# An encoder layer on eight cores: the output projection half by half, the second last chunk finished in front, the last stores on other queues

## The chip, the cores and the metric

The kernel runs on one Trainium2 chip, on all 8 NeuronCores, each with its own share of the batch. Nothing passes between the cores. The metric is the device time of the slowest core in microseconds. A core has TensorE (matmuls), VectorE, ScalarE, GpSimd and SyncE; in the profile they are PE (PEld for its weight loads), DVE, ACT, POOL and SP. A name with a q behind it (SPq) is the engine's instruction queue, from which DMAs are issued.

## The reference

Each layer does the following on x of shape (32, 2048, 1024), float32:

```
h  = x * rsqrt(mean(x*x) + 1e-6) * pre_g
p  = h @ W_in                          # (.., 2560) = u_A | v_A | g_A | z_B | g_B, 512 each
A  = gelu(u_A) * (W_s LN(gelu(v_A)) + b_s)      # chunks of 128 positions, 4 heads
Bf = Linear_g(Re(DFT2(z_B)))                    # over the sequence and the group's 128 channels
y  = concat[A * silu(g_A), Bf * silu(g_B)] @ W_out
out = x + y * rsqrt(mean(y*y) + 1e-6) * post_g
```

The change concerns the last two lines: the product with W_out (1024 x 1024), the norm over its 1024 columns, and the sum with x.

## The kernel before, in words

A core computes 4 of the 32 batches. A batch has 2048 positions, worked on in 4 blocks of 512 for the input projection (lines 508 and 509) and in 16 chunks of 128 for the output projection (line 670). The instructions of all engines follow one list of steps, made by `steps` (lines 44 to 166): a step is a kind with a number, such as ("wf", 16 * b + p) for the output projection of chunk p of batch b, and each engine walks the list and issues what it has to do for each step. Order between engines is kept by semaphores alone: a count that one engine raises and the other waits for. PSUM has 8 banks of 128 x 512 float32, given out in turn in the order of the list.

A chunk of the output projection goes through these instructions:

- TensorE, step wf (lines 656 to 673): 16 matmuls of 128x128 by 128x512. The inner dimension has 8 parts `e`: 4 from `gu` (branch A), 4 from `sgb` (branch B). For each `e` the two halves `dh` of the 1024 output columns are computed in turn, into two banks. The count mm["wf"] rises once, behind the sixteenth.
- ScalarE, step wf (lines 769 to 779): for each half a Square with the sum along the row, into two columns of `SSY`; an ACTIVATE and an ACTIVATION_READ_ACCUMULATOR in the trace, line 778.
- VectorE, step wf (lines 932 to 943): for each half, the product of the bank with post_g into `ot` (line 942). It waits for ScalarE's Square of that half.
- GpSimd, step wf (lines 988 to 994): `SY` = the sum of both halves' columns (989), `TY` = SY + eps (991), `RY` = TY to the power -0.5 (994).
- VectorE, step wb (lines 944 to 952): out = ot * RY + x, in place in the buffer `xr` that holds the chunk of x (line 951); one instruction of 1024 columns, for the very last chunk two of 512. This is called the finish of a chunk here.
- GpSimd, step wb (lines 995 to 1001): the store. Of the very last chunk only the second half; the first half is SyncE's (line 490).

The list has wf of chunk p, then wb of chunk p - 1; so VectorE multiplies chunk p and then finishes chunk p - 1. The steps "xr" load the chunk of x through SyncE into one of six buffers, named s_he, s_ho and s_vn in the trace, as they share their memory. At its end GpSimd waits for all stores (lines 1002 to 1004). For chunks 0, 1, 4, 5, 8 and 9 of a batch two steps B, the last stage of branch B (line 653 on TensorE, 930 on VectorE), stand behind the chunk's own.

Of the kernel before, what the change touches and what calls it, by code (L numbers as in the profile page):

```python
# [11 lines left out]
ALU = mybir.AluOpType  # L12
# [5 lines left out]
D = 1024  # L18
# [25 lines left out]
def steps(NB):  # L44
# [76 lines left out]
    for b in range(NB):  # L121
        for blk in range(4):
            n = 4 * b + blk
            if n < 2:
                continue
            v, u, gb, ga, gate = (four(k, n) for k in ("v", "u", "gb", "ga", "gate"))

            m = n + 1
            at = {4: [("fold", n)]}
            if m < N:  # L130
                at[0] = [("x", 4 * m), ("x", 4 * m + 1), ("xl", 4 * m + 2), ("xl", 4 * m + 3)]
                at[5] = [("x", 4 * m + 2), ("x", 4 * m + 3)]
            loads = [("xt", m + 1), ("xl", 4 * m + 4), ("xl", 4 * m + 5)] if m + 1 < N else []
            if blk < 3:
                tasks = v + u + gb + z(n) + ga
                at[10] = [("rb", m)]
                for i in range(4):
                    at[11 + i] = [("h", 4 * m + i)]
                at[15] = loads
                if n == 2:  # L140
                    for k in range(8):
                        at.setdefault(1 + 2 * k, []).append(("wo", k))
                    at.setdefault(17, []).append(("tz", 0))
                tasks += gate
            else:
                t = [tile(b, i) for i in range(5)]
                tasks = v + u + gb[0:2] + z(n) + [("zN", b)]
                tasks += t[0] + gb[2:3] + t[1] + gb[3:4] + t[2] + ga[0:1] + t[3] + ga[1:2] + t[4] + ga[2:3] + [("B", 16 * b + g) for g in range(4)] + ga[3:4] + gate
                if m < N:
                    at[9] = [("rb", m)] + four("h", m)  # L150
                    at[15] = loads
                at[18] = [("xr", 16 * b + p) for p in range(5)]
            yield from run(tasks, at)
        yield ("xr", 16 * b + 5)
        for p in range(16):
            yield ("wf", 16 * b + p)
            if p >= 1:
                yield ("wb", 16 * b + p - 1)
                if p + 5 < 16:
                    yield ("xr", 16 * b + p + 5)  # L160

            if p < 12 and p % 4 < 2:
                q = p // 4 + 1
                yield ("B", 16 * b + 4 * q + 2 * (p % 4))
                yield ("B", 16 * b + 4 * q + 2 * (p % 4) + 1)
        yield ("wb", 16 * b + 15)
# [8 lines left out]
N_XR = 6  # L175
# [25 lines left out]
def build_program(NB):  # L201
# [30 lines left out]
    with es:  # L232
# [92 lines left out]
        ld_wo = [sem(f"ld_wo{i}") for i in range(2)]  # L325
        ld_nyq = sem("ld_nyq")
        st_out = [sem(f"st_out{i}") for i in range(N_XR)]
        st_last = sem("st_last")

        c_set, wsb_done, cst_done, wb_done, wi_done, wia_done, wz_done, wo_done, tz_done = (  # L330
            sem("c_set"), sem("wsb_done"), sem("cst_done"), sem("wb_done"), sem("wi_done"), sem("wia_done"), sem("wz_done"), sem("wo_done"), sem("tz_done"))
# [83 lines left out]
        def _(h):  # L415
            h.dma_start(out=preg, in_=preg_h[:, :]).then_inc(ld_preg, 16)
            for kind, o in order:
# [59 lines left out]
                elif kind == "xr":  # L477
# [8 lines left out]
                        d._wait_ge(mm["gate"], 16 * b + 12 + 4 * (s - 4))  # L486
                    d.then_inc(ld_xr[s], 16)
            o = 16 * NB - 1
            i = out_chunk(15)
            h.dma_start(out=out_h[NB - 1, i * 128:(i + 1) * 128, 0:512], in_=xr[15 % N_XR][:, 0:512])._wait_ge(fin_done, o + 1).then_inc(st_last, 16)  # L490

        @block.tensor
        def _(h):
# [18 lines left out]
            for kind, o in order:  # L512
# [143 lines left out]
                elif kind == "wf":  # L656
                    b, i = divmod(o, 16)
                    if o == 0:
                        h.wait_ge(wo_done, 8)

                    if i % 8 == 0:
                        h.wait_ge(gate_done, 16 * b + 8 + i)
                    bank_free(kind, o, 0)
                    bank_free(kind, o, 1)
                    c = out_chunk(i)
                    ts = slice(c * 128, (c + 1) * 128)
                    for e in range(8):
                        lhsT = gu[:, e, ts] if e < 4 else sgb[:, e - 4, ts]
                        for dh in range(2):
                            m = h.matmul(pM[bank[kind, o, dh]][:], lhsT=lhsT, rhs=wo[:, e, dh * 512:(dh + 1) * 512], start=e == 0, stop=e == 7)  # L670
                            if e == 0 and dh == 0 and i % 4 == 0:
                                m._wait_ge(bo_done, 16 * b + i + 4)
                    m.then_inc(mm["wf"], 1)
                elif kind == "const":
                    h.wait_ge(ld_wsT, 16)
                    for var in range(2):
                        bank_free("R", var)
                        h.matmul(pM[bank["R", var, 0]][:], lhsT=ones, rhs=wsT_f[:, var, :], start=True, stop=True).then_inc(mm["R"], 1)

        @block.scalar  # L680
        def _(h):
            for kind, o in order:
# [39 lines left out]
                elif kind == "u":  # L722
# [3 lines left out]
                        h.wait_ge(mm["R"], 2)  # L726
                        h.wait_ge(wb_done, 4)
                    if b >= 1 and blk == 0 and e == 0:
                        h.wait_ge(mm["wf"], 16 * b)
                    h.activation(out=gu[:, e, blk * 512:(blk + 1) * 512], in_=pM[bank[kind, o, 0]][:], func=AF.Gelu  # L730
                                 )._wait_ge(mm["u"], o + 1).then_inc(gu_done, 1)
                elif kind == "v":
# [36 lines left out]
                elif kind == "wf":  # L769
                    for dh in range(2):  # L770
                        j = 2 * o + dh
                        if j >= 2:
                            h.wait_ge(sqy_done, j - 1)
                        if o >= 8 and dh == 0:
                            h.wait_ge(sy_done, o - 7)
                        if o % 16 == 0 and dh == 0:
                            h.wait_ge(vn_done, 16 * (o // 16) + 16)
                        h.activation(out=gv[j % 2][:], in_=pM[bank[kind, o, dh]][:], func=AF.Square, scale=1.0 / 32.0, accum_out=col(SSY, 2, o, dh)  # L778
                                     )._wait_ge(mm["wf"], o + 1).then_inc(sqy_done, 1)

        @block.vector
        def _(h):
# [172 lines left out]
        def _(h):  # L955
# [5 lines left out]
            for kind, o in order:  # L961
# [24 lines left out]
                elif kind == "tz":  # L986
                    h.memset(T[:, :, :, 0:1], 0.0)._wait_ge(wo_done, 8).then_inc(tz_done, 1)
                elif kind == "wf":
                    h.tensor_tensor(out=col(SY, 1, o), in0=col(SSY, 2, o, 0), in1=col(SSY, 2, o, 1), op=ALU.add
                                    )._wait_ge(sqy_done, 2 * o + 2).then_inc(sy_done, 1)  # L990
                    h.tensor_tensor(out=col(TY, 1, o), in0=col(SY, 1, o), in1=c_eps, op=ALU.add)._wait_ge(sy_done, o + 1).then_inc(ty_done, 1)
                    if o >= 8:
                        h.wait_ge(fin_done, o - 7)
                    h.tensor_tensor(out=col(RY, 1, o), in0=col(TY, 1, o), in1=c_mh, op=ALU.pow)._wait_ge(ty_done, o + 1).then_inc(ry_done, 1)
                elif kind == "wb":
                    b, p = divmod(o, 16)
                    s, i = p % N_XR, out_chunk(p)
                    if o < 16 * NB - 1:
                        h.dma_start(out=out_h[b, i * 128:(i + 1) * 128, :], in_=xr[s])._wait_ge(fin_done, o + 1).then_inc(st_out[s], 16)
                    else:  # L1000
                        h.dma_start(out=out_h[b, i * 128:(i + 1) * 128, 512:D], in_=xr[s][:, 512:D])._wait_ge(fin_done, o + 2).then_inc(st_out[s], 16)
            for s in range(N_XR):
                h.wait_ge(st_out[s], 16 * XR_PER_BATCH[s] * NB)
            h.wait_ge(st_last, 16)
    return nc


# [100 lines left out]
```

## Time and profile before

| | |
|---|---|
| median of 3 runs | 890.5 us (889.99 to 890.79) |
| profiled execution, its own time | 889.2 us |
| its span, slowest core (core 5) | 887.7 us |
| spans of the eight cores | 879.6 to 887.7 us |
| PE busy | 828.0 us, 93% |
| DVE, ACT, POOL busy | 575.9, 379.8, 263.9 us |
| line 670, output projection | 1024 matmuls |

The profile is one execution, taken on the slowest core. Its span runs from the first to the last instruction; the execution's own time holds the start and the end around it as well. A busy share over the whole span is an average over stages; what ends last in a stage is read from the chain of waits and from the timeline. Matmuls overlap in the pipeline, so the time of one (379 ns) is not the distance from one to the next; that is read from a piece with its count. Times are in us from the span's start.

### The profile page before, as it was taken

Reading aid. Unit: us, or ns where it says so; the run is one execution under the profiler, and the core shown is the slowest. Engines: PE = TensorE matmul, PEld = TensorE weight load, DVE = VectorE, ACT = ScalarE, POOL = GpSimd, SP = SyncE. Lnnn points to the kernel's source line nnn. Section 1 sums busy time; section 2 is a strip of 40 time slices with the busy share of each in tenths; the row PEclk is TensorE's granted clock in tenths of the full one; section 3 lists DMA queues with packets and bytes.
Section 4 is the critical chain, followed back from the end, with each engine's and each line's share of the span. In section 5 each row is a group of like instructions: output and inputs, shape, how many; then the busy total and the mean of one; then the engine's idle time right before and its main releaser. Section 6 shows DMA issues by size and latency. Waiting matters only on the chain.

```text
span 887.7 us, 13277 instructions; the slowest of 8 cores (879.6 to 887.7 us)
## 1 busy us (share of the span) xinstructions
PE 828.0 (93%) x4336; PEld 418.6 (47%) x4336; DVE 575.9 (65%) x857; ACT 379.8 (43%) x761; POOL 263.9 (30%) x515
## 2 busy tenths in 40 slices
PE   4989898798999999998999999998999999998993
PEld 1445554354444464464444464464444554554441
DVE  1557475578876546569886546568886545648884
ACT  3344337632335645632336545532336456342331
POOL 0013203312443422402443332312444223202343
PEclk9899999999999999999999999999999999998997
DMA  8857557371783542472783641562684642004584
GB/s 241 280 174 227 185 167 217 111 261 52 259 280 116 173 143 78 160 229 80 245 278 120 189 143 58 180 187 99 212 301 151 191 115 77 1 2 141 170 278 169
DMA packets 44130, 149.51 MB, mean 168 GB/s; under 512 B 5440, under 2 KB 5728, under 8 KB 43936
## 3 DMA queue, kind: packets, MB, share of 16 engines
q1 hardware_dynamic: 34912, 115.37, 42.8%
q0 software_dynamic: 9152, 33.30, 9.3%
q8 instruction: 37, 0.61, 0.3%
q14 instruction: 29, 0.24, 0.1%
HBM read 115.06 MB, written 33.55 MB: 167 GB/s over the span
## 4 chain that ended last, share of the span: by engine, by line
PE 80%; DVE 6%; issue 6%; DMA 3%; POOL 2%; ACT 1%; SPq 1%; DVEq 0%; ACTq 0%; POOLq 0%
PE p_M L509 32%; PE p_M L670 25%; PE p_M L508 11%; PE p_M L589 5%; PE p_M L653 2%; DMA s_E<-identf 1%; PE p_M L606 1%; DMA s_T<-w_out 1%; DVE s_T L925 1%; DVE s_T L920 1%; PE p_M L541 1%; DVE s_T L919 1%; DVE s_E L897 1%; PE p_M L564 1%; PE p_M L574 1%
## 5 line engine op out<-in xcount | busy, mean ns | idle before, releaser
L509 PE MATMUL p_M<-s_H,s_wi 128*128 128x512 bf16 x1536 | 353.0, 385 | 1.4 <-DVE s_H L850 1.4
L509 PEld LDWEIGHTS p_M<-s_H,s_wi 128*128 128x128 bf16 x1536 | 150.4, 98 | 185.5 <-issue 9.7
L985 POOL TENSOR_TENSOR s_gu<-s_gu,s_sga 128x512 bf16<-128x512 bf16 x64 | 75.0, 1172 | 253.8 <-ACT s_sga L745 253.8
L778 ACT ACTIVATE s_gv<-p_M 128x512 f32<-128x512 f32 x128 | 75.2, 593 | 156.4 <-PE p_M L670 156.4
L670 PE MATMUL p_M<-s_wo,s_sgb 128*128 128x512 bf16 x512 | 121.0, 379 | 0.0
L670 PE MATMUL p_M<-s_wo,s_gu 128*128 128x512 bf16 x512 | 120.9, 379 | 0.0
L508 PE MATMUL p_M<-s_wi,s_H 128*128 128x512 bf16 x512 | 113.4, 379 | 4.5 <-ACT s_sga L745 3.4
L942 DVE TENSOR_TENSOR s_zt<-p_M,s_postg 128x512 f32<-128x512 f32 x128 | 82.4, 686 | 39.0 <-ACT s_gv L778 37.3
L850 DVE TENSOR_TENSOR s_H<-s_xt,p_M 128x1024 bf16<-128x1024 f32 x64 | 73.9, 1219 | 46.5 <-PE p_M L564 40.5
L880 DVE SCALAR_TENSOR_TENSOR p_M<-p_M,s_cols,s_cst 128x512 f32<-128x512 f32 x64 | 48.1, 751 | 73.1 <-PE p_M L606 73.0
L745 ACT ACTIVATE s_sga<-p_M 128x512 bf16<-128x512 f32 x64 | 38.2, 597 | 98.4 <-PE p_M L509 98.2
L508 PEld LDWEIGHTS p_M<-s_wi,s_H 128*128 128x128 bf16 x512 | 49.6, 98 | 63.0 <-issue 5.6
L670 PEld LDWEIGHTS p_M<-s_wo,s_sgb 128*128 128x128 bf16 x512 | 50.1, 98 | 60.4
L670 PEld LDWEIGHTS p_M<-s_wo,s_gu 128*128 128x128 bf16 x512 | 49.9, 98 | 59.6
L794 DVE TENSOR_SCALAR s_vn<-s_gv,s_stt 128x512 bf16<-128x512 f32 x64 | 35.8, 559 | 59.2 <-POOL s_stt L980 59.2
L737 ACT ACTIVATE s_gv<-p_M 128x512 f32<-128x512 f32 x64 | 37.7, 594 | 67.6 <-DVE s_vn L794 48.7
L740 ACT ACTIVATE s_sgb<-p_M 128x512 bf16<-128x512 f32 x64 | 37.6, 598 | 61.0 <-PE p_M L509 60.9
L977 POOL TENSOR_TENSOR s_stt<-s_stt,s_cols 128x1 f32<-128x1 f32 x64 | 12.1, 190 | 170.9 <-DVE s_stt L788 170.7
L687 ACT ACTIVATE s_xs<-s_xs 128x1024 f32<-128x1024 f32 x56 | 58.8, 1056 | 3.6 <-DMA s_xs<-x 3.3
L787 DVE BATCH_NORM_STATS2 s_stt<-s_gv 128x6 f32<-128x512 f32 x64 | 43.9, 686 | 9.0 <-ACT s_gv L737 9.0
L885 DVE TENSOR_TENSOR s_gu<-p_M,s_gu 128x512 bf16<-128x512 f32 x64 | 44.2, 691 | 7.6 <-POOL s_gu L985 5.4
L930 DVE SCALAR_TENSOR_TENSOR s_sgb<-p_M,s_cols,s_sgb 128x512 bf16<-128x512 f32 x64 | 44.6, 744 | 2.2 <-PE p_M L653 2.2
(99 smaller groups left out, 880.9 us busy)
## 6 DMA issues: line engine op xcount, KB each, us to landing
s_xt<-xT SPq DMA_DIRECT2D x64, 512.0 KB, 7.0
s_xs<-x SPq DMA_DIRECT2D x56, 512.0 KB, 7.6
s_he<-x SPq DMA_DIRECT2D x24, 512.0 KB, 5.5
s_ho<-x SPq DMA_DIRECT2D x24, 512.0 KB, 5.8
out<-s_he POOLq DMA_DIRECT2D x24, 512.0 KB, 3.9
out<-s_ho POOLq DMA_DIRECT2D x23, 512.0 KB, 5.7
s_vn<-x SPq DMA_DIRECT2D x16, 512.0 KB, 5.1
out<-s_vn POOLq DMA_DIRECT2D x16, 512.0 KB, 5.3
```

What stands on the lines that cost most here:

```text
L508: return h.matmul(pm[:], lhsT=Hn[:, k, t0:t0 + 128], rhs=wi[:, k, c0:c0 + 512], start=k == 0, stop=k == 7)
L509: return h.matmul(pm[:].rearrange("p (a c) -> p a c", a=2), lhsT=wi[:, k, c0 + 128 * j:c0 + 128 * (j + 1)], rhs=halves(Hn[:, k, :]), start ...
L589: m = h.matmul(pz[:, :, part], lhsT=f[:, k, cols_], rhs=wiz[:, k, :, part], start=k == 0, stop=k == 7)
L670: m = h.matmul(pM[bank[kind, o, dh]][:], lhsT=lhsT, rhs=wo[:, e, dh * 512:(dh + 1) * 512], start=e == 0, stop=e == 7)
L687: h.activation(out=xs[s][:], in_=xs[s][:], func=AF.Square, scale=1.0 / 32.0, accum_out=col(SSX, 1, o))._wait_ge(ld_x[s], 16 * (o // 2 - 3) ...
L778: h.activation(out=gv[j % 2][:], in_=pM[bank[kind, o, dh]][:], func=AF.Square, scale=1.0 / 32.0, accum_out=col(SSY, 2, o, dh))._wait_ge(mm ...
L850: h.tensor_tensor(out=out, in0=in0, in1=in1, op=ALU.mult)._wait_ge(ld_xt[i], 16 * (n + 1)).then_inc(h_done, 1)
L880: h.scalar_tensor_tensor(out=p2, in0=p2, scalar=lng[:, hh:hh + 1], in1=cb, op0=ALU.mult, op1=ALU.add)._wait_ge(mm["gate"], o + 1).then_inc ...
L885: h.tensor_tensor(out=gus, in0=pm[:].rearrange("p (i f c) -> p i f c", i=2, f=2), in1=gus, op=ALU.mult)._wait_ge(gate1_done, o + 1).then_i ...
L930: h.scalar_tensor_tensor(out=sg, in0=pM[bank[kind, o, 0]][:].rearrange("p (k c) -> p k c", k=2), scalar=bfc[:, g:g + 1], in1=sg, op0=ALU.a ...
L942: h.tensor_tensor(out=ot[o % 2][:, cs], in0=pM[bank[kind, o, dh]][:], in1=postg[:, cs], op=ALU.mult)._wait_ge(sqy_done, 2 * o + dh + 1).th ...
L985: h.tensor_tensor(out=gus, in0=gus, in1=sga[o % 2][:], op=ALU.mult)._wait_ge(sga_done, o + 1).then_inc(gm_done, 1)
```

## The change

Four things are done.

1. TensorE computes all 8 parts of half 0, then all 8 of half 1, and raises mm["wf"] after each. The waits on that count are scaled to it.
2. GpSimd's two additions are rearranged: SY = half 0's column + eps, TY = SY + half 1's column. ScalarE's guard on reusing the columns waits for TY in place of SY.
3. In the last batch the step wb of chunk 14 stands ahead of wf of chunk 15 in the list.
4. The store of chunk 14 of the last batch goes from GpSimd's queue to SyncE's, and the store of the second half of chunk 15 from GpSimd's to ScalarE's.

```
@@ steps @@
         for p in range(16):
+            if p == 15 and b == NB - 1:
+                yield ("wb", 16 * b + 14)
             yield ("wf", 16 * b + p)
-            if p >= 1:
+            if p >= 1 and (p < 15 or b < NB - 1):
                 yield ("wb", 16 * b + p - 1)
@@ sync @@
             o = 16 * NB - 1
+            i = out_chunk(14)
+            h.dma_start(out=out_h[NB - 1, i * 128:(i + 1) * 128, :], in_=xr[14 % N_XR])._wait_ge(fin_done, o).then_inc(st_last[2], 16)
             i = out_chunk(15)
-            h.dma_start(out=out_h[NB - 1, i * 128:(i + 1) * 128, 0:512], in_=xr[15 % N_XR][:, 0:512])._wait_ge(fin_done, o + 1).then_inc(st_last, 16)
+            h.dma_start(out=out_h[NB - 1, i * 128:(i + 1) * 128, 0:512], in_=xr[15 % N_XR][:, 0:512])._wait_ge(fin_done, o + 1).then_inc(st_last[0], 16)
@@ tensor @@
-                    for e in range(8):
-                        lhsT = gu[:, e, ts] if e < 4 else sgb[:, e - 4, ts]
-                        for dh in range(2):
+                    for dh in range(2):
+                        for e in range(8):
+                            lhsT = gu[:, e, ts] if e < 4 else sgb[:, e - 4, ts]
                             m = h.matmul(pM[bank[kind, o, dh]][:], lhsT=lhsT, rhs=wo[:, e, dh * 512:(dh + 1) * 512], start=e == 0, stop=e == 7)
...
-                    m.then_inc(mm["wf"], 1)
+                        m.then_inc(mm["wf"], 1)
@@ scalar @@
-                        h.wait_ge(mm["wf"], 16 * b)
+                        h.wait_ge(mm["wf"], 32 * b)
...
-                            h.wait_ge(sy_done, o - 7)
+                            h.wait_ge(ty_done, o - 7)
...
-                                     )._wait_ge(mm["wf"], o + 1).then_inc(sqy_done, 1)
+                                     )._wait_ge(mm["wf"], 2 * o + dh + 1).then_inc(sqy_done, 1)
+
+            o = 16 * NB - 1
+            s, i = 15 % N_XR, out_chunk(15)
+            h.dma_start(out=out_h[NB - 1, i * 128:(i + 1) * 128, 512:D], in_=xr[s][:, 512:D])._wait_ge(fin_done, o + 2).then_inc(st_last[1], 16)
@@ gpsimd @@
-                    h.tensor_tensor(out=col(SY, 1, o), in0=col(SSY, 2, o, 0), in1=col(SSY, 2, o, 1), op=ALU.add
-                                    )._wait_ge(sqy_done, 2 * o + 2).then_inc(sy_done, 1)
-                    h.tensor_tensor(out=col(TY, 1, o), in0=col(SY, 1, o), in1=c_eps, op=ALU.add)._wait_ge(sy_done, o + 1).then_inc(ty_done, 1)
+                    h.tensor_tensor(out=col(SY, 1, o), in0=col(SSY, 2, o, 0), in1=c_eps, op=ALU.add
+                                    )._wait_ge(sqy_done, 2 * o + 1).then_inc(sy_done, 1)
+                    h.wait_ge(sy_done, o + 1)
+                    h.tensor_tensor(out=col(TY, 1, o), in0=col(SY, 1, o), in1=col(SSY, 2, o, 1), op=ALU.add)._wait_ge(sqy_done, 2 * o + 2).then_inc(ty_done, 1)
...
-                    if o < 16 * NB - 1:
+                    if o < 16 * NB - 2:
                         h.dma_start(out=out_h[b, i * 128:(i + 1) * 128, :], in_=xr[s])._wait_ge(fin_done, o + 1).then_inc(st_out[s], 16)
-                    else:
-                        h.dma_start(out=out_h[b, i * 128:(i + 1) * 128, 512:D], in_=xr[s][:, 512:D])._wait_ge(fin_done, o + 2).then_inc(st_out[s], 16)
```

TensorE, the last chunk before; p_M2 and p_M3 are its two banks:

```order
L670 MATMUL p_M2<-s_wo,s_gu 128x512
L670 MATMUL p_M3<-s_wo,s_gu 128x512
L670 MATMUL p_M2<-s_wo,s_gu 128x512
L670 MATMUL p_M3<-s_wo,s_gu 128x512
L670 MATMUL p_M2<-s_wo,s_gu 128x512
L670 MATMUL p_M3<-s_wo,s_gu 128x512
```

and the last two chunks now:

```order
L674 MATMUL p_M0<-s_wo,s_gu 128x512 x4
L674 MATMUL p_M0<-s_wo,s_sgb 128x512 x4
L674 MATMUL p_M1<-s_wo,s_gu 128x512 x4
L674 MATMUL p_M1<-s_wo,s_sgb 128x512 x4
L674 MATMUL p_M2<-s_wo,s_gu 128x512 x4
L674 MATMUL p_M2<-s_wo,s_sgb 128x512 x4
L674 MATMUL p_M3<-s_wo,s_gu 128x512 x4
L674 MATMUL p_M3<-s_wo,s_sgb 128x512 x4
```

The 16 matmuls of a chunk are the same; each bank now gets its eight in a row.

VectorE, the end of the program before (942 the multiplications, 951 the finishes; the banks p_M2 and p_M3 are chunk 15's):

```order
L942 TENSOR_TENSOR s_zt<-p_M1,s_postg 128x512 [waits sqy_done]
L951 SCALAR_TENSOR_TENSOR s_he<-s_zt,s_stt,s_he 128x1024 [waits yg_done,ry_done,ld_xr1]
L942 TENSOR_TENSOR s_zt<-p_M2,s_postg 128x512 [waits fin_done,sqy_done]
L942 TENSOR_TENSOR s_zt<-p_M3,s_postg 128x512 [waits sqy_done]
L951 SCALAR_TENSOR_TENSOR s_ho<-s_zt,s_stt,s_ho 128x1024 [waits yg_done,ry_done,ld_xr2]
L951 SCALAR_TENSOR_TENSOR s_ho<-s_zt,s_stt,s_ho 128x512 [waits yg_done,ry_done,ld_xr3]
L951 SCALAR_TENSOR_TENSOR s_ho<-s_zt,s_stt,s_ho 128x512
```

and now:

```order
L950 TENSOR_TENSOR s_zt<-p_M1,s_postg 128x512 [waits sqy_done]
L959 SCALAR_TENSOR_TENSOR s_he<-s_zt,s_stt,s_he 128x1024 [waits yg_done,ry_done,ld_xr1]
L959 SCALAR_TENSOR_TENSOR s_ho<-s_zt,s_stt,s_ho 128x1024 [waits yg_done,ry_done,ld_xr2]
L950 TENSOR_TENSOR s_zt<-p_M2,s_postg 128x512 [waits fin_done,sqy_done]
L950 TENSOR_TENSOR s_zt<-p_M3,s_postg 128x512 [waits sqy_done]
L959 SCALAR_TENSOR_TENSOR s_ho<-s_zt,s_stt,s_ho 128x512 [waits yg_done,ry_done,ld_xr3]
L959 SCALAR_TENSOR_TENSOR s_ho<-s_zt,s_stt,s_ho 128x512
```

The finish of chunk 14 (the one with ld_xr2) has moved ahead of chunk 15's two multiplications.

## Rows read from the trace of the kernel before

**Rows 1.** List of cores: span, mean granted TensorE clock.
```profile
core 5: 887.7 us, clock 0.982
core 7: 879.6 us, clock 0.985
```

**Rows 2.** The page, core 5: busy time, its share of the span, instructions.
```profile
PE 828.0 (93%) x4336; PEld 418.6 (47%) x4336; DVE 575.9 (65%) x857; ACT 379.8 (43%) x761; POOL 263.9 (30%) x515
```

**Rows 3.** The page: one of line 670's two groups, count, busy, mean ns, idle ahead.
```profile
L670 PE MATMUL p_M<-s_wo,s_gu 128*128 128x512 bf16 x512 | 120.9, 379 | 0.0
```

**Rows 4.** Chain of waits in time order, core 5: start, length, piece, count.
```profile
758.29 6.99 PE p_M L509 x32
...
766.17 6.91 PE p_M L508 x32
...
853.29 20.73 PE p_M L670 x96
```

**Rows 5.** Timeline, core 5, PE and ACT: start, length, instructions.
```profile
872.12 1.89 PE L670 MATMUL p_M<-s_wo,s_sgb 128*128 128x512 bf16 x8
...
874.05 0.60 ACT L778 ACTIVATE s_gv<-p_M 128x512 f32<-128x512 f32 x1 [2.19 <-PE p_M L670]
874.63 0.59 ACT L778 ACTIVATE s_gv<-p_M 128x512 f32<-128x512 f32 x1
875.11 0.20 ACT L778 ACTIVATION_READ_ACCUMULATOR s_gv<-p_M 128x1 f32 x1
```

**Rows 6.** Timeline, core 5, POOL.
```profile
869.03 0.56 POOL L994 TENSOR_TENSOR s_stt<-s_stt,s_cols 128x1 f32<-128x1 f32 x1
...
872.57 1.65 POOL L994 TENSOR_TENSOR s_stt<-s_stt,s_cols 128x1 f32<-128x1 f32 x1 [0.17 <-POOL s_stt L991]
...
875.40 0.18 POOL L989 TENSOR_TENSOR s_stt<-s_stt 128x1 f32<-128x1 f32 x1 [0.63 <-ACT s_gv L778]
...
875.93 0.56 POOL L994 TENSOR_TENSOR s_stt<-s_stt,s_cols 128x1 f32<-128x1 f32 x1
...
878.88 0.54 POOL L1001 DMA_DIRECT2D out<-s_ho  x1 [0.74 <-DVE s_ho L951]
```

**Rows 7.** Timeline, core 5, DVE.
```profile
869.07 1.27 DVE L951 SCALAR_TENSOR_TENSOR s_he<-s_zt,s_stt,s_he 128x1024 f32<-128x1024 f32 x1
...
872.52 1.27 DVE L951 SCALAR_TENSOR_TENSOR s_he<-s_zt,s_stt,s_he 128x1024 f32<-128x1024 f32 x1
874.77 1.29 DVE L942 TENSOR_TENSOR s_zt<-p_M,s_postg 128x512 f32<-128x512 f32 x2 [0.97 <-ACT s_gv L778]
875.97 2.60 DVE L951 SCALAR_TENSOR_TENSOR s_ho<-s_zt,s_stt,s_ho 128x1024 f32<-128x1024 f32 x3
877.17 1.41 DVE L951 SCALAR_TENSOR_TENSOR s_ho<-s_zt,s_stt,s_ho 128x512 f32<-128x512 f32 x2
```

**Rows 8.** SP's store; issues (KB, us to landing); windows (last: clock, DMA share, GB/s).
```profile
877.94 0.35 SPq L490 DMA_DIRECT2D out<-s_ho  x1
...
out<-s_ho SPq DMA_DIRECT2D x1, 256.0 KB, 3.2
out<-s_ho POOLq DMA_DIRECT2D x1, 256.0 KB, 3.0
s_cols<-preg_col SPq DMA_DIRECT2D x1, 4.0 KB, 1.8
...
879.00:879.50 0.50, 0.00 (x0) 0.00 (x0) 0.00 (x0) 0.00 (x0) 0.42 (x1) 0.50 1.04 426
...
882.00:887.70 5.70, 0.00 (x0) 0.00 (x0) 0.00 (x0) 0.00 (x0) 0.00 (x0) 0.50 0.00 0
```

**Rows 9.** Core 5's chain and window (last: clock, DMA share, GB/s); core 7's chain.
```profile
811.50 3.41 PE p_M L509 x8
812.00:815.00 3.00, 3.00 (x10) 1.17 (x9) 0.98 (x2) 0.05 (x1) 0.00 (x0) 0.50 0.00 0
...
805.46 1.75 PE p_M L509 x8
```

More of the change, by code:

```diff
@@ L327, in build_program @@
         st_out = [sem(f"st_out{i}") for i in range(N_XR)]
-        st_last = sem("st_last")
+        st_last = [sem(f"st_last{i}") for i in range(3)]
         c_set, wsb_done, cst_done, wb_done, wi_done, wia_done, wz_done, wo_done, tz_done = (
@@ L997, in _ @@
                     s, i = p % N_XR, out_chunk(p)
-                    if o < 16 * NB - 1:
+                    if o < 16 * NB - 2:
                         h.dma_start(out=out_h[b, i * 128:(i + 1) * 128, :], in_=xr[s])._wait_ge(fin_done, o + 1).then_inc(st_out[s], 16)
-                    else:
-                        h.dma_start(out=out_h[b, i * 128:(i + 1) * 128, 512:D], in_=xr[s][:, 512:D])._wait_ge(fin_done, o + 2).then_inc(st_out[s], 16)
             for s in range(N_XR):
-                h.wait_ge(st_out[s], 16 * XR_PER_BATCH[s] * NB)
-            h.wait_ge(st_last, 16)
+                h.wait_ge(st_out[s], 16 * (XR_PER_BATCH[s] * NB - (s in (14 % N_XR, 15 % N_XR))))
+            for s in st_last:
+                h.wait_ge(s, 16)
     return nc
```

## The prediction

> **What bounds the kernel now.** I read the list of cores first [rows 1]: the slowest, core 5, spans 887.7 us, the quickest 879.6, though all run the same program. Then the page: TensorE is busy for 93% of the span [rows 2]. The output projection (line 670, 1024 matmuls in two equal groups, one of them shown) has no idle time ahead of it [rows 3], and the chain in order of time ends in 96 of its matmuls without a gap, 20.73 us [rows 4]. So within the four output projections nothing that ScalarE, VectorE or GpSimd does earlier can be worth anything: TensorE doesn't wait for them. What is left is the time behind the last matmul. On core 5 that matmul ends at 872.12 + 1.89 = 874.01 [rows 5], and the span at 887.7: 13.7 us, of which the last 5.7 or so have neither an instruction nor a transfer [rows 8].
>
> The tail, step by step, from the timeline. ScalarE squares half 0 of chunk 15 (the sixteenth of the batch) at 874.05, half 1 at 874.63, whose sum is read out by 875.11 + 0.20 = 875.31, 0.68 after its start; so half 0's sum is there at 874.73 [rows 5]. Both halves start only after all 16 matmuls, as there is one count for the chunk. GpSimd makes its first addition at 875.40, 0.09 after that, the second, and takes the power from 875.93 to 876.49 [rows 6]. VectorE multiplies the halves from 874.77 (1.29 us for two), then finishes chunk 14 from 875.97, and only then, from 877.17 to 878.58, the two halves of chunk 15 [rows 7]. Their factor had been ready at 876.49: VectorE's queue is late, by 0.7 us for the first half. GpSimd issues the last store at 878.88, 0.30 after VectorE's end, and it lands 3.0 later, at 881.9 [rows 6, 8]. 5.8 us from there to the span's end are the program's way out.
>
> **The change, part by part.**
> *Halves one after the other.* The same 1024 matmuls, each with its own weight load as before; 64 more signals. Their pace before is 20.73 / 96 = 0.2159 us; lines 508 and 509, which already fill one bank with eight matmuls in a row, run at 6.91 / 32 = 0.2159 and 6.99 / 32 = 0.2184 [rows 4]. Bounds: nothing, or 1024 x 0.0025 = 2.6 us. I take nothing: line 508's operands are contiguous like line 670's, and line 509's are two pieces of a wider row. A gain is excluded, since the pace can't be better than that of all dense stretches shown.
> Half 0 of each chunk is complete 8 x 0.216 = 1.73 us earlier. In the stage this is spent on waiting; after the last chunk it takes one Square, one multiplication and one addition off the tail. Half 1's Square then begins at 874.05 in place of 874.63, and its sum is there at 874.73.
>
> *GpSimd's additions.* The first (half 0 + eps) no longer waits for half 1; the second waits for half 1 and for the first, the power behind them. At the end: second addition 0.09 after the sum, as the first has now, 874.82; power one half of 875.93 - 875.40 later, 0.27: 875.09 to 875.65 where it was 876.49. What is queued behind the new wait on GpSimd is the power and, for other chunks, the store of the chunk before, which wait for VectorE anyway. ScalarE's Square now waits for the second addition of eight chunks ago, long done.
>
> *Chunk 14 in front.* VectorE's order becomes: both multiplications of 14, finish 13, finish 14, both multiplications of 15, finish 15 in halves. Chunk 14's matmuls end at 874.01 - 3.46 = 870.55, its half 1 is multiplied at 870.55 + 0.76 = 871.31 (as 874.01 to 874.77), and each multiplication holds VectorE for 0.60 ((875.97 - 874.77) / 2, [rows 7]), each whole finish for 1.20 (875.97 to 877.17). So finish 13 at 871.91, finish 14 at 873.11, multiplications of 15 at 874.31 and 874.91 (half 1 could go at 874.77: 0.14 lost, and hidden, as the power ends later), free at 875.5. The power of chunk 14 runs at 871.63 to 872.19, in time for 873.11. The halves of chunk 15 then begin with the power's end, near 875.70, and end 1.41 later, at 877.11. It was 878.58: **1.47 us gained on VectorE**. What is late next is the power, not VectorE.
>
> *The stores.* Chunk 14 leaves SyncE at about 874.4 and is gone when the halves come; before, it was issued behind VectorE's 877.17 and shared the engines with them (from 879.0 to 879.5 all 16 were full, [rows 8]). Half 0 goes from SyncE at 876.4. Half 1 goes from ScalarE, which has nothing else to do. SyncE started its store at 877.94, 0.02 after the first half's end (877.17 + 0.75, [rows 7, 8]), GpSimd 0.30 after the second's: 0.27 saved. From issue to landing the rows have 3.2 us (SyncE, 256 KB beside 512 KB), 3.0 (GpSimd, 256 KB) and 1.8 (SyncE, 4 KB) [rows 8]. Half 1 alone moves 256 KB in 0.6 (426 GB/s in the same rows), so 1.8 + 0.6 = 2.4 at the least, 3.2 at the most. ScalarE's queue has no row at all; I take SyncE's and 2.7, between the ends and nearer to neither: 0.3 saved, bounds +0.6 and -0.2.
> The Trainium skill (DMA: Bandwidth & Descriptors, Rules for kernel authors) speaks against this part: spreading DMAs over the issuing engines only saves the issue, as all run on the same 16 engines. The rows so far agree (3.2 against 3.0 us). By the rule the store part would bring its 0.27 alone.
>
> Sum on the profiled execution: 1.47 + 0.27 + 0.3 = 2.0 us; last landing 877.14 + 2.7 = 879.8, span 885.7. That execution took 889.2 us for its span of 887.7, so 887.2 after the change. The median of the runs is 890.5, 1.3 above it: **888.5 us**. With the bounds of the store (2.4 to 3.2) the gain is 1.5 to 2.3.
>
> **The rivals.**
> *GpSimd is held up by VectorE (B).* For it: the power of chunk 14 started at 872.57, just after VectorE's finish (872.52 to 873.80), and took 1.65 us; the one at 869.03, started 0.04 ahead of such a finish, took 0.56 [rows 6, 7]. Before, nobody waited for it. Now finish 14 stands behind that power, and finishes 13 and 14 run back to back from 871.91 to 874.4, with GpSimd's store of 13 and the first addition of 15 in them. By my times the power of 14 starts 0.28 ahead of finish 13, and the power of 15 (875.09) meets only multiplications that read PSUM, beside which the additions ran at their usual 0.18. Against me is that the first addition can be held to 874.4 + 0.4 = 874.8, on the edge of the second's 874.82. If a power pays the 1.65 - 0.56 = 1.09 on the path, the gain falls to 0.9: 889.6 us.
> The Trainium skill (SBUF — State Buffer, SBUF: two separate sides) has this as a rule: VectorE with two SBUF inputs and GpSimd exclude each other for a whole instruction, and the first one wins. The 1.65 us row agrees; a power already running at 869.03 did not hold VectorE up (1.27), which the rule's other half would have it do. By that other half finish 13 would start at 872.19, with the power's end, and the last halves 0.1 later than summed above: 888.6 in place of 888.5.
>
> *The pace falls (C), the case on the slower side.* If eight matmuls in a row into one bank run like line 509, 2.6 us come on top in the four stages: 888.5 + 2.6 = 891.1, slower by 0.6. It decides from 2.0 / 1024 = 2.0 ns a matmul. For it: line 509 [rows 4]. Against: line 508, in the same rows.
>
> *The clock of the slowest core (D).* Ahead of the last output projection core 5 was granted 0.50 of its clock (1.2 of 2.4 GHz) from 812 to 815, and its eight matmuls of line 509 took 3.41 us; core 7's, at the same place in the program, took 1.75 [rows 9]. The change touches none of this, but the time is that of the unluckiest of 8 cores. Eight matmuls more at the lower level on it are 1.66 us, and I take that as the bad case: 890.2.
>
> *The change doesn't do what it says (E):* the way out is counted from something else than the last landing (then only the order of stores matters), or ScalarE's first DMA of the whole program is slow. A landing that takes 1.5 longer than the 2.7 taken, as I bound a cold queue by half of a whole store, gives 890.0. Nothing in the rows speaks for either: the last landing is followed by nothing that is timed [rows 8].
>
> **How the numbers follow.** Likeliest (A) 0.60, 888.5, its own range 887.6 to 889.3; B 0.14, 889.6; C 0.06, 891.1; D at its bad case 0.12, 890.2; E 0.08, 890.0. The range that leaves 2 in 10 out, with the 0.8 us that the runs of before spread over (889.99 to 890.79) on both sides of A: 887.0 to 890.2. 0.2% of 890.5 is 1.8 us, about what a measurement of this kernel can tell from no change. A's gain of 2.0 with bounds 1.5 to 2.3 and that spread on top passes it in some five sixths of its cases, and D's lucky side adds little: faster 0.54. Slower by over 1.8 needs C with bad luck or a slow first DMA: 0.05. The rest, 0.41, is within.
>
> **What would show it.** Right: from the last matmul to the span's end 11.7 us instead of 13.7; line 674 at 0.216 us a matmul, with no idle time before it; on VectorE two finishes of 1024 columns back to back ahead of the last two multiplications, the last half ending 3.1 us after the last matmul (now 4.6); the last power starting 1.1 us after it; the last store 0.05 us behind VectorE, landing 2.4 to 3.2 later. Wrong: a power of 1.6 us among the last two, a pace over 0.217, a gap ahead of line 674, a landing on ScalarE's queue over 3.2, or a remainder behind the last landing that differs from 5.8 us.

## The result, and the profile after

The changed kernel takes 887.55 us (median of 6 runs) where the kernel before takes 890.81 (6 runs); their ratio is 0.9957, 95% interval 0.9940 to 0.9973. Two later series of the same comparison gave 0.9963 (0.9935 to 0.9992) and 0.9979 (0.9960 to 0.9997). The mean of the three, 0.9966, is 3.0 us. The forecast was a gain of 2.0 us, 888.5. The median lies in its range (887.0 to 890.2), but by the ratio the gain is 3.8 us (2.4 to 5.3), and the 2.0 lie outside that interval: the sign was right, the size too small. The two later intervals are wide enough to hold 2.0 as well; that it was too small is read from the tail below. In some executions of either kernel the cores of one die, or of both, were granted less of the clock and took up to 1030 us, and the ratios leave those executions out (but see e1).

The page of the changed kernel, from its slowest core, core 7: its first line, and one of the two groups of the output projection, now line 674.

```profile
span 885.8 us, 13343 instructions; the slowest of 8 cores (881.8 to 885.8 us)
...
L674 PE MATMUL p_M<-s_wo,s_gu 128*128 128x512 bf16 x512 | 131.4, 379 | 0.0
```

The chain of waits on that core, in order of time (start, length, piece, count); it answers to [rows 4]:

```profile
854.28 13.83 PE p_M L674 x64
```

13.83 / 64 = 0.2161 us a matmul, the old pace, and nothing idle ahead of them, as in [rows 3]. (The group's busy sum has grown from 120.9 to 131.4 without the stage being longer. Matmuls overlap, and a run of 8 in the timeline lasts 1.89 us [rows 5] while two runs of 4 last 2 x 1.03: the overlap is counted again at each change between the two groups, and there are now twice as many changes.) In the trace's records each of the four output projections lasts 57.63 us from its first to its last matmul on all eight cores, in both kernels. So the stage gained and lost nothing.

The tail, core 7, from the timeline: last matmuls, then ScalarE, GpSimd, VectorE and the three stores. It answers to [rows 5 to 8].

```profile
873.97 1.03 PE L674 MATMUL p_M<-s_wo,s_sgb 128*128 128x512 bf16 x4
...
873.31 0.60 ACT L782 ACTIVATE s_gv<-p_M 128x512 f32<-128x512 f32 x1 [1.04 <-PE p_M L674]
875.04 0.60 ACT L782 ACTIVATE s_gv<-p_M 128x512 f32<-128x512 f32 x1 [1.04 <-PE p_M L674]
875.53 0.20 ACT L782 ACTIVATION_READ_ACCUMULATOR s_gv<-p_M 128x1 f32 x1
...
872.62 0.56 POOL L1003 TENSOR_TENSOR s_stt<-s_stt,s_cols 128x1 f32<-128x1 f32 x1
874.49 0.59 POOL L1008 DMA_DIRECT2D out<-s_he  x1 [1.31 <-DVE s_he L959]
875.10 0.33 POOL L997 TENSOR_TENSOR s_stt<-s_stt,s_cols 128x1 f32<-128x1 f32 x1
875.80 0.19 POOL L1000 TENSOR_TENSOR s_stt<-s_stt 128x1 f32<-128x1 f32 x1 [0.37 <-ACT s_gv L782]
876.07 0.56 POOL L1003 TENSOR_TENSOR s_stt<-s_stt,s_cols 128x1 f32<-128x1 f32 x1
...
872.91 1.27 DVE L959 SCALAR_TENSOR_TENSOR s_he<-s_zt,s_stt,s_he 128x1024 f32<-128x1024 f32 x1
874.11 1.28 DVE L959 SCALAR_TENSOR_TENSOR s_ho<-s_zt,s_stt,s_ho 128x1024 f32<-128x1024 f32 x1
875.30 1.28 DVE L950 TENSOR_TENSOR s_zt<-p_M,s_postg 128x512 f32<-128x512 f32 x2
876.82 1.41 DVE L959 SCALAR_TENSOR_TENSOR s_ho<-s_zt,s_stt,s_ho 128x512 f32<-128x512 f32 x2 [0.24 <-POOL s_stt L1003]
...
875.41 0.35 SPq L492 DMA_DIRECT2D out<-s_ho  x1
877.60 0.34 SPq L494 DMA_DIRECT2D out<-s_ho  x1
878.27 0.38 ACTq L787 DMA_DIRECT2D out<-s_ho  x1
```

The last matmul ends at 873.97 + 1.03 = 875.00. From there: the second Square at 0.04, the last power from 1.07 to 1.63, the last two finishes from 1.82 to 3.23, the last store's issue at 3.27. The bracket in the last row of VectorE says that VectorE is now idle for 0.24 until the power is there; before, the power was there 0.68 ahead of VectorE [rows 6, 7]. And these are the issues (KB, us to landing) and two windows (last three numbers: granted clock, DMA share, GB/s):

```profile
out<-s_ho SPq DMA_DIRECT2D x1, 512.0 KB, 3.3
out<-s_ho SPq DMA_DIRECT2D x1, 256.0 KB, 2.0
out<-s_ho ACTq DMA_DIRECT2D x1, 256.0 KB, 2.1
...
878.50:879.00 0.50, 0.00 (x0) 0.00 (x0) 0.00 (x0) 0.00 (x0) 0.00 (x0) 1.00 1.01 393
880.50:885.80 5.30, 0.00 (x0) 0.00 (x0) 0.00 (x0) 0.00 (x0) 0.00 (x0) 0.50 0.00 0
```

The last store lands at 878.27 + 2.1 = 880.4, and the span ends 5.5 later. From the last matmul to the end it is 885.83 - 875.00 = 10.83 us, where it was 13.67 on core 5 before. The trace's records, which have one digit more than the rows on issues, divide it so:

| us | before (core 5) | after (core 7) | gained | forecast |
|---|---|---|---|---|
| last matmul to VectorE's end | 4.57 | 3.24 | 1.33 | 1.47 |
| VectorE's end to the last issue | 0.30 | 0.03 | 0.27 | 0.27 |
| issue to landing | 3.03 | 2.08 | 0.96 | 0.3 |
| landing to the span's end | 5.77 | 5.49 | 0.28 | 0 |
| sum | 13.67 | 10.84 | 2.84 | 2.04 |

### The profile page after: what moved, and what is told of

Read it like the earlier page. It is cut to its first block, busy times and chain, and to the rows that moved or that the text cites. A ratio compares the mean times of both kernels' runs of the same rounds, so it can differ in the third digit from the quotient of the medians.

```text
span 885.8 us, 13343 instructions; the slowest of 8 cores (881.8 to 885.8 us)
## 1 busy us (share of the span) xinstructions
PE 829.5 (94%) x4336; PEld 419.1 (47%) x4336; DVE 579.2 (65%) x857; ACT 387.9 (44%) x761; POOL 262.5 (30%) x513
## 4 chain that ended last, share of the span: by engine, by line
PE 81%; DVE 6%; issue 5%; DMA 3%; POOL 1%; ACT 1%; SPq 1%; DVEq 0%; ACTq 0%; POOLq 0%
PE p_M L513 33%; PE p_M L674 24%; PE p_M L512 11%; PE p_M L593 5%; PE p_M L657 2%; DMA s_T<-w_out 1%; DMA s_E<-identf 1%; PE p_M L610 1%; DVE s_T L933 1%; DVE s_T L928 1%; PE p_M L545 1%; DVE s_T L927 1%; DVE s_E L905 1%; PE p_M L568 1%; PE p_M L578 1%
## 5 line engine op out<-in xcount | busy, mean ns | idle before, releaser
L674 PE MATMUL p_M<-s_wo,s_sgb 128*128 128x512 bf16 x512 | 131.4, 379 | 0.0
L674 PE MATMUL p_M<-s_wo,s_gu 128*128 128x512 bf16 x512 | 131.4, 379 | 0.0
L950 DVE TENSOR_TENSOR s_zt<-p_M,s_postg 128x512 f32<-128x512 f32 x128 | 87.6, 689 | 32.5 <-ACT s_gv L782 27.1
```

Source lines behind the costliest of these rows:

```text
L950: h.tensor_tensor(out=ot[o % 2][:, cs], in0=pM[bank[kind, o, dh]][:], in1=postg[:, cs], op=ALU.mult)._wait_ge(sqy_done, 2 * o + dh + 1).th ...
```

## The experiments

The tail, from the last matmul's end to the span's end, repeats from core to core within 0.25 us (in e3 within 0.42), while whole spans differ by far more, and with the granted clock: in one trace of the changed kernel (e13) core 0 spans 890.8 us at 0.976 and core 1 881.0 at 0.987, with tails of 10.80 and 10.83. So the verdicts rest on the tail. The table has times from the last matmul's end, as medians over the eight cores of each trace's records. Of e5 to e8 there is one execution each (889.3, 891.8, 890.1 and 891.3 us; the kernel before took 891.4 beside them), so only their tails can be used.

| kernel | VectorE's end | last issue | span's end |
|---|---|---|---|
| before | 4.57 | 4.87 | 13.69 |
| changed, three traces | 3.24 | 3.27 | 10.96, 10.83, 10.84 |
| e1 halves only | 3.97 | 4.27 | 13.08 |
| e2 chunk 14 in front only | 5.21 | 5.51 | 13.60 |
| e3 stores only | 4.56 | 4.60 | 12.72 |
| e5 changed, old stores | 3.99 | 4.28 | 12.40 |
| e6 changed, last half on GpSimd | 3.24 | 3.53 | 11.44 |
| e7 changed, last half on SyncE | 3.24 | 3.27 | 10.82 |
| e8 changed, chunk 14 not in front | 3.97 | 4.00 | 12.09 |
| e9 changed, final waits on SyncE | 3.24 | 3.27 | 7.02 |
| e11 before, final waits on SyncE | 4.56 | 4.86 | 10.94 |

**The changed kernel twice more: is there a gain outside the tail?** No edit.

> The changed kernel once more. Theory T: all that the change does lies behind the last matmul: from its end to the span's end 10.84 us on every core (profile of the changed kernel) where it was 13.67 (before), so 2.8 us of the 890.8, a ratio of 0.9968; the rest of the first measured ratio, 0.9957, is which clock the slowest core was granted. Rival R1: the body got faster too, by about 1 us: then the ratio stays near 0.9957 and the four output projections take less than the 57.634 us from first to last matmul start that both kernels show.

> The changed kernel once more, on the chip of the two others, for their ratios. Theory T: tail 10.84, ratio 0.9968; mean span of the cores of undisturbed dies 2.8 us under that of the kernel before. Rival R1: 3.8 us under it, ratio 0.9957.

Measured: ratios 0.9963 and 0.9979, median tails 10.83 and 10.84 (single cores 10.79 to 10.98; in the first trace 10.83 to 11.05, so not 10.84 on every core), the output projections 57.63 us. In the mean span of all cores of a series, the luck of the slowest one averages out. Taken over the dies whose four cores were all granted more than 0.97, it falls from 885.19 to 882.25 in the series of e4 and from 886.75 to 884.08 in that of e13: 2.9 +- 0.3 and 2.7 +- 0.4 us (standard errors, each core counted by itself). The same comparison, each within its own series, gives 6.7 us for e9, 2.6 for e11, 1.2 for e3, 0.8 for e1 and 0.3 the other way for e2 (+- 0.3 to 0.4 each), and so follows the tails of the table. Theory T stands, and R1 falls. The tail's 2.8 us lie inside the first ratio's interval (2.4 to 5.3). That the rest of its 3.8 is the clock of the slowest cores is likely from this, but was not shown for that series.

**e1: half by half alone.** The kernel before with these parts of the change:

```
+                    for dh in range(2):
+                        for e in range(8):
...
+                        m.then_inc(mm["wf"], 1)
+                    h.tensor_tensor(out=col(SY, 1, o), in0=col(SSY, 2, o, 0), in1=c_eps, op=ALU.add
```

> The kernel before with parts 1 and 2 alone (half by half, GpSimd's additions rearranged); order of chunk 14 and all stores as before. Theory T: VectorE has finish 14 between the multiplications and the last halves, so of the 1.73 us that half 0 is early only one multiplication, 0.6 us, is saved: last half ends 3.98 us after the last matmul (4.57 before), span end 13.1 after it (13.67). Rival R2 (the power is what ended last before): the power starts 0.84 earlier, so 0.84 is saved: 12.8.

Measured: VectorE's end at 3.97, tail 13.08, as T says; R2 (12.8) falls. Its ratio, 1.0084 with an interval of 1.0016 to 1.0152, points the other way. It rests on three executions, and in two of them two cores spanned 899 to 901 us at a granted clock of 0.95. The profile is one of these two: on cores 0 and 1 the first of the four output projections lasted 67.9 and 67.7 us, where it and the others lasted 57.63 everywhere else. So this ratio says nothing of the change, and the verdict is by the tail. Only 0.60 of the 1.73 us come through: VectorE's order still has the 1.20 us of chunk 14 between.

**e2: chunk 14 in front alone.**

```
+            if p == 15 and b == NB - 1:
+                yield ("wb", 16 * b + 14)
             yield ("wf", 16 * b + p)
-            if p >= 1:
+            if p >= 1 and (p < 15 or b < NB - 1):
```

> The kernel before with part 3 alone: chunk 14 finished ahead of chunk 15's multiplications; GpSimd's store of 14 thereby stands ahead of its additions for chunk 15. Theory T: that store waits for VectorE's finish of 14 and takes 0.59, so the power of 15 starts 2.4 to 3.0 us after the last matmul (1.92 before) and the last half ends 4.4 to 5.0 after it (4.57): no gain, tail 13.5 to 14.1. Rival R3 (the queue of VectorE alone counts, as the prediction had it for this part): the last half ends at 4.1, tail 13.2.

Measured: VectorE's end at 5.21, 0.6 later than before and 0.2 later than T's range; tail 13.60, ratio 0.9999 (0.9963 to 1.0036): nothing gained, and R3 (13.2) falls. Core 4's timeline, GpSimd and VectorE (951 is line 953 here, the power 996, the store 1001); the last matmul ends at 874.27:

```profile
872.78 1.28 DVE L953 SCALAR_TENSOR_TENSOR s_he<-s_zt,s_stt,s_he 128x1024 f32<-128x1024 f32 x1
872.84 1.64 POOL L996 TENSOR_TENSOR s_stt<-s_stt,s_cols 128x1 f32<-128x1 f32 x1 [0.17 <-POOL s_stt L993]
874.65 1.28 DVE L953 SCALAR_TENSOR_TENSOR s_ho<-s_zt,s_stt,s_ho 128x1024 f32<-128x1024 f32 x1 [0.59 <-POOL s_stt L996]
...
876.24 0.53 POOL L1001 DMA_DIRECT2D out<-s_ho  x1 [1.20 <-DVE s_ho L953]
876.78 0.21 POOL L991 TENSOR_TENSOR s_stt<-s_stt 128x1 f32<-128x1 f32 x1
877.34 0.56 POOL L996 TENSOR_TENSOR s_stt<-s_stt,s_cols 128x1 f32<-128x1 f32 x1
878.07 1.41 DVE L953 SCALAR_TENSOR_TENSOR s_ho<-s_zt,s_stt,s_ho 128x512 f32<-128x512 f32 x2 [0.94 <-POOL s_stt L996]
```

Two things are to be seen. The power of chunk 14 begins 0.06 us behind a finish of VectorE and takes 1.64 instead of 0.56, and here VectorE waits for it (0.59). That is rival B's mechanism on the path: the Trainium skill (SBUF — State Buffer, Who interferes with whom) has it that a VectorE instruction with two SBUF inputs contends with a GpSimd one that reads SBUF, and the trace agrees. And the store of chunk 14 (876.24) now stands between GpSimd and its additions for chunk 15, whose sums are ready by then: the power is late, and VectorE waits another 0.94. Yet the last store, issued 0.64 later than before, finds nothing in its way and lands 2.3 after its issue, not 3.0:

```profile
out<-s_ho SPq DMA_DIRECT2D x1, 256.0 KB, 2.0
out<-s_ho POOLq DMA_DIRECT2D x1, 256.0 KB, 2.3
```

**e3: the stores alone.**

```
+            h.dma_start(out=out_h[NB - 1, i * 128:(i + 1) * 128, :], in_=xr[14 % N_XR])._wait_ge(fin_done, o).then_inc(st_last[2], 16)
...
+            h.dma_start(out=out_h[NB - 1, i * 128:(i + 1) * 128, 512:D], in_=xr[s][:, 512:D])._wait_ge(fin_done, o + 2).then_inc(st_last[1], 16)
```

> The kernel before with part 4 alone: chunk 14's store on SyncE's queue, the last half's on ScalarE's. Theory T: what a landing takes is set by the transfers that are under way with it. Here 1 MB leaves from about 4.5 us after the last matmul, 2.5 us at 426 GB/s, so the last landing is at 7.4 (7.9 before), 2.8 us from its issue at 4.6; tail 12.9. Rival R4: ScalarE's queue is quicker in itself than GpSimd's: 2.1 us from issue to landing as in the changed kernel (3.0 on GpSimd's before), landing at 6.7, tail 12.2.

Measured: tail 12.72, ratio 0.9976 (0.9949 to 1.0002), between T and R4 and nearer to T. The issues of its slowest core:

```profile
out<-s_ho SPq DMA_DIRECT2D x1, 512.0 KB, 2.7
out<-s_ho SPq DMA_DIRECT2D x1, 256.0 KB, 2.7
out<-s_ho ACTq DMA_DIRECT2D x1, 256.0 KB, 2.6
```

On ScalarE's queue a landing took 2.6 with 768 KB ahead of it and 2.1 in the changed kernel. T had the transfers start at 4.5; the records show the first packet at 4.07 to 4.12, 0.8 behind SyncE's issue. R4 falls with the 2.6; T was right in kind and 0.2 too high.

**e5: the changed kernel with the old stores.**

```
-                    if o < 16 * NB - 2:
+                    if o < 16 * NB - 1:
```

and the last half's store back on GpSimd.

> The changed kernel with the three last stores as before (chunk 14 and the last half on GpSimd, half 0 on SyncE). Theory T: GpSimd's store of 14 stands ahead of its additions of 15, waits for finish 14 (0.4 us after the last matmul) and takes 0.3 + 0.6; the power of 15 then starts at 1.8 in place of 1.07, the last half ends at 3.9 in place of 3.23, and the span 12.4 to 12.6 after the last matmul. Rival R5 (the stores bring only their own issue and transfer): last half at 3.23, issue at 3.53, landing 3.0 later, 5.8 to the end: but for a late power, 12.3 with no later half.

Measured: VectorE's end 3.99 (T 3.9), tail 12.40 (T 12.4 to 12.6). R5 had a tail of 12.3, but with VectorE's end at 3.23: it falls by that, not by the tail. GpSimd and VectorE of its slowest core, whose last matmul ends at 875.39:

```profile
876.07 0.53 POOL L1002 DMA_DIRECT2D out<-s_ho  x1 [0.61 <-DVE s_ho L953]
876.62 0.20 POOL L991 TENSOR_TENSOR s_stt<-s_stt,s_cols 128x1 f32<-128x1 f32 x1
877.23 0.56 POOL L997 TENSOR_TENSOR s_stt<-s_stt,s_cols 128x1 f32<-128x1 f32 x1
877.96 1.41 DVE L953 SCALAR_TENSOR_TENSOR s_ho<-s_zt,s_stt,s_ho 128x512 f32<-128x512 f32 x2 [0.99 <-POOL s_stt L997]
```

The power is at 1.84 (877.23), not at 1.07: GpSimd's store of chunk 14 is in front of it. So the store's move to SyncE is worth 0.75 us on VectorE's side, apart from all transfers.

**e6, e7: does the queue of the last half matter?** The changed kernel with that one store on GpSimd (e6) or on SyncE behind half 0 (e7).

```
         @block.scalar
-            h.dma_start(out=out_h[NB - 1, i * 128:(i + 1) * 128, 512:D], in_=xr[s][:, 512:D])._wait_ge(fin_done, o + 2).then_inc(st_last[1], 16)
         @block.gpsimd (e6), @block.sync (e7)
+            h.dma_start(out=out_h[NB - 1, i * 128:(i + 1) * 128, 512:D], in_=xr[s][:, 512:D])._wait_ge(fin_done, o + 2).then_inc(st_last[1], 16)
```

> The changed kernel with only the very last half's store on GpSimd's queue in place of ScalarE's; chunk 14 and half 0 stay on SyncE's. Theory T (a landing takes what is under way beside it): issue at 3.53 after the last matmul, 0.3 later than on ScalarE, landing 2.1 to 2.4 after it, as nothing is in its way; tail 11.3 to 11.5 (10.84). Rival R4 (GpSimd's queue is slower in itself): landing 3.0 after the issue, as in the kernel before; tail 12.0 to 12.3.

> The changed kernel with all three last stores on SyncE's queue. Theory T: SyncE is free again 0.35 us after half 0's issue, ahead of half 1, and the transfers use the same engines; tail 10.8 to 11.0, as in the changed kernel. Rival R6 (a second hardware queue lets the last half overtake): 0.3 to 0.6 later, 11.2 to 11.4.

Measured: e6 11.44, e7 10.82. The last store of e6 and both halves of e7:

```profile
out<-s_ho POOLq DMA_DIRECT2D x1, 256.0 KB, 2.3
```

```profile
out<-s_ho SPq DMA_DIRECT2D x2, 256.0 KB, 2.0
```

With nothing in the way 256 KB land 2.3 after GpSimd's issue and 2.0 to 2.1 after SyncE's or ScalarE's. In the records the first packet moves 0.85 us after the issue on SyncE's and ScalarE's queues and 1.2 after it on GpSimd's. R4 (3.0 on GpSimd) and R6 fall. ScalarE's queue itself brings nothing, as SyncE's does as well. Of e6's 0.6 us, nearly 0.3 are the later issue, 0.25 the landing, and 0.1 is behind it.

**e8: the changed kernel without chunk 14 in front.**

```
-            if p == 15 and b == NB - 1:
-                yield ("wb", 16 * b + 14)
             yield ("wf", 16 * b + p)
-            if p >= 1 and (p < 15 or b < NB - 1):
+            if p >= 1:
```

> The changed kernel without part 3: chunk 14 is finished behind chunk 15's multiplications. VectorE's last half ends at 3.98 us after the last matmul (3.23). Theory T: chunk 14's store leaves SyncE only at 2.7, and 1 MB needs 2.5 to 2.8 us from 3.5 on; last landing near 6.6, tail 12.0: VectorE's 0.75 is worth 1.2 through the transfers. Rival R7 (only VectorE's delay counts): tail 10.84 + 0.75 = 11.6.

Measured: VectorE's end 3.97, tail 12.09: T (12.0), and R7 (11.6) falls. The last half lands 2.6 after its issue:

```profile
out<-s_ho ACTq DMA_DIRECT2D x1, 256.0 KB, 2.6
```

VectorE is 0.73 later and the span 1.2: the rest is chunk 14's 512 KB, which now leave just ahead of the halves. Part 3 alone brought nothing (e2) and is worth 1.2 us here, where the store of chunk 14 is not on the engine that makes the factor.

**e9, e11: what the last 5.5 us are.** The final waits for all stores move from GpSimd to SyncE, in the changed kernel (e9) and in the one before (e11).

```
         @block.sync
+            for s in range(N_XR):
+                h.wait_ge(st_out[s], ...)
+            for s in st_last:
+                h.wait_ge(s, 16)
...
         @block.gpsimd
-            for s in range(N_XR):
-                h.wait_ge(st_out[s], ...)
-            for s in st_last:
-                h.wait_ge(s, 16)
```

> The changed kernel with the final waits for all stores on SyncE in place of GpSimd; nothing else moved. Theory T: the 5.1 us between GpSimd's last wait and the span's end are GpSimd's own way out, a piece of constant length that begins when its last instruction is through, whatever the stores do. GpSimd is then through with the power at 1.63 us after the last matmul, its way out ends at 6.8 to 7.0, beside the tail, and SyncE sees the last landing at 5.4: tail 6.8 to 7.3 (10.84), a ratio to the kernel before of 0.992 to 0.993. Rival R8: the way out begins when all engines are through, or hangs on the last landing: tail 10.8 as before, ratio 0.9965.

> The kernel before with the final waits on SyncE in place of GpSimd. Theory T: GpSimd's last instruction is the store of the last half, through at 5.4 after the last matmul, so its way out of 5.3 ends at 10.7 to 10.9: tail 10.8 (13.67), the same gain as the whole change brings, ratio 0.9968. Rival R8: tail 13.7, ratio 1.000.

Measured: e9 tail 7.02, ratio to the kernel before 0.9926 (0.9900 to 0.9952), 6.6 us; e11 tail 10.94 (T 10.8), ratio 0.9969 (0.9947 to 0.9992). T in both; R8 falls. Slowest core of e9, its span, its last matmuls, GpSimd's last instruction, the last store and a window:

```profile
span 882.4 us, 13343 instructions; the slowest of 8 cores (877.3 to 882.4 us)
...
874.36 1.03 PE L678 MATMUL p_M<-s_wo,s_sgb 128*128 128x512 bf16 x4
876.46 0.56 POOL L1007 TENSOR_TENSOR s_stt<-s_stt,s_cols 128x1 f32<-128x1 f32 x1
878.66 0.37 ACTq L791 DMA_DIRECT2D out<-s_ho  x1
880.70:882.40 1.70, 0.00 (x0) 0.00 (x0) 0.00 (x0) 0.00 (x0) 0.00 (x0) 0.51 0.00 0
```

GpSimd is through at 877.02, and the span ends 5.4 later; in the changed kernel it waited until the last landing (880.34) and the span ended 5.49 after that; in e11 its last instruction ends at 5.41 behind the last matmul, and the span 5.5 later. In the records GpSimd has a closing piece of its own there, 5.13 us long in the changed kernel and 5.29 in the one before, on every core. In e9 and e11 its record begins 0.03 us ahead of GpSimd's last instruction and lasts 5.75 and 5.87, and it ends 5.16 and 5.30 behind the end of that instruction. So its length counts from the end of GpSimd's work, not from the last landing. In every trace the program ends 0.23 after it on all cores, and in both kernels of this comparison it stood behind the last landing for no reason but that the waits were GpSimd's. e9 beats both: 885.57 us (median of 7 runs) where the kernel before had 892.26 in that series.

## Why the prediction was right or wrong

- *The stage.* Right: pace 0.2161 (0.2159 forecast), no idle time, 57.63 us. Rival C fell; line 509's slower pace does not come with eight matmuls in a row into one bank. That it comes with its operands was argued and not tried.
- *Halves, additions.* Right: second Square at 0.04, second addition at 0.80 (0.81 forecast), power from 1.07 to 1.63 (1.08 to 1.64). The sum of these took the Square and one addition off the path.
- *VectorE's order.* Right in its times, but by a reckoning that left something out: finish 14 at -0.89 (forecast -0.90), multiplications from 0.30, and the power is what ends last. The two finishes began at 1.82, not 1.69: between the power's end and VectorE's start lay 0.19, where the sum had 0.05. So 1.33 gained, not 1.47. e1, e2, e3 and e5 add what the forecast did not see: with part 3 the store of chunk 14 stands ahead of GpSimd's additions for chunk 15, and the gain on VectorE is there only because part 4 takes that store away. Without part 4 it is 0.6 (e5), with part 3 alone VectorE ends 0.6 later (e2). The forecast counted nothing for this and came out near by luck: both parts were in the same change. Parts 1 and 2 together, part 3 and part 4 alone are worth 0.6, 0.1 and 1.0 us of tail, 1.7 in sum, and all together 2.8. Parts 3 and 4 without part 1 were not run.
- *The issue.* Right: 0.03 behind VectorE.
- *The landing.* **This is the step that failed most.** It had "2.4 at the least, 3.2 at the most", and 2.7, so a gain of 0.3; it was 2.08, below the least, and the gain 0.96. The two rows for 256 KB, 3.2 and 3.0, were both taken with chunk 14's 512 KB under way, which the prediction knew for the first of them and did not take out of the second. The lower end was built by adding a transfer time to the 1.8 us of a 4 KB load, as though that row were a floor; it was no store, and not of this place. e6 and e7 give the numbers that were missing: 2.3 and 2.0 for the same bytes with the way clear. So 0.7 of the 0.96 are what the change moved out of the last store's way (3.0 to 2.3), and only 0.25 is the queue. By the rule cited from the Trainium skill (DMA: Bandwidth & Descriptors, Rules for kernel authors) spreading stores over engines only saves the issue. Between SyncE and ScalarE the runs agree (e7 10.82, changed 10.84); off GpSimd the landing came 0.25 sooner as well (e6). And "the store part would bring its 0.27 alone" did not hold: part 4 alone brought 1.0 us of tail (e3), as the order in time changed too.
- *The way out.* **This failed too.** It was taken as 5.8 and the same in both; it was 5.77 and then 5.49. The records show GpSimd's closing piece 0.16 shorter (5.13 for 5.29) and two satisfied waits of 0.06 fewer between the last landing and it. Where GpSimd issues all 64 stores the piece counts 5.29 (before, e1, e2, e5), with 63 it is 5.21 (e6), with 62 it is 5.13 (changed, e3, e7, e8). Whether all stores count there or only the last ones was not tried. The two failed steps together are 0.94 us that the sum had too little, and VectorE's 0.14 it had too much: 2.84 for 2.04. The larger miss is that this was written off as the program's way out. Rival E named the possibility and gave it no number on the fast side: it was worth 3.8 us more (e9).
- *Rival B.* Its mechanism exists: first addition of chunk 15 0.33 instead of 0.20 (875.10), and 1.64 for a power in e2. On the path of the changed kernel it costs nothing, because the power of 14 starts 0.29 ahead of finish 13 (872.62 and 872.91), the margin that the forecast named. The other half of the rule that the prediction cites from the Trainium skill (SBUF — State Buffer, SBUF: two separate sides), that VectorE would wait for a running power, isn't seen: finish 13 began 0.61 after the start of its multiplication, as without a power beside it (0.60 a multiplication, [rows 7]), and took 1.27.
- *Rival D.* Perhaps the remainder between the tail's 2.8 and the first ratio's 3.8. The same program gave 0.9957, 0.9963 and 0.9979 in three series, and its slowest core spanned 885.8, 888.3 and 890.8 in the three profiled executions. The 1.0 us are less than the 1.66 that the prediction allowed for.

## What to carry to other kernels

Read the end of a kernel as its own stage: from the last matmul write down each engine's last end, each issue, each landing and what is left, and ask of every piece which engine it belongs to. A time from issue to landing is not a property of a queue; take out what was under way beside it before it is used for another place. And a step that is moved ahead in a common list moves on every engine: its store can land in front of the very instruction that the path needs.

## What the runs showed of the hardware

- 256 KB to HBM with nothing more than the other half ahead: 2.0 to 2.1 us from issue to landing on SyncE's and ScalarE's queues, 2.3 on GpSimd's; 2.6 to 3.4 with 512 KB just ahead (e1, e3, e8, before).
- From GpSimd's last instruction or wait to the end of the program it is 5.4 to 5.5 us, of which 5.1 to 5.3 are a closing piece of GpSimd's own, and the end waits for it: 7.02 us of tail instead of 10.8 once it may begin early (e9), 10.94 instead of 13.69 in the kernel before (e11).
- A power of 128x1 on GpSimd that begins 0.05 us behind a VectorE instruction with two operands in SBUF takes 1.64 us in place of 0.56 (before, e2); begun 0.04 or 0.29 us ahead of it, 0.56, and VectorE's instruction takes its usual 1.27 (before, changed).
